# Branch gates token-major in a hybrid encoder layer, with half the gate matmuls and the retention branch placed ahead of the attention normalization

## Chip, cores and metric

The kernel runs on all 8 cores of one Trainium2 chip. Each core handles its own share of the batch (2 prompt sequences of 2048 tokens and 4 sample sequences of 32 tokens) with nothing exchanged between cores. The metric is the device time of one execution in microseconds, that of the slowest core.

## What is computed

One layer of a hybrid encoder. The part that matters here is the mixing of the two branches:

```
a = rmsnorm(h); z = a @ w_in          # columns: attention q|k|v, retention q|k|v|gate, gate_d, gate_r
o_d = rmsnorm(diff_attention(...), g_da) * (1 - lam_init)
o_r = rmsnorm(retention(...), g_rt) * silu(gr)
mix = sigmoid(gate_d) * (o_d @ w_bd) + sigmoid(gate_r) * (o_r @ w_br)
h = h + mix @ w_o
h = h + down(gelu(causal_dwconv3(f @ w_g)) * (f @ w_u)),  f = rmsnorm(h)
h = h + (p @ w_pe) * sigmoid(rmsnorm(h) @ w_pg)
```

D_MODEL is 1024, there are 4 heads of 128 in each branch, w_in is 1024 x 5632, w_bd and w_br are 512 x 1024, w_o is 1024 x 1024. The two gates are each 1024 columns of w_in, from column 3584 (gate_d) and 4608 (gate_r).

## The kernel before, in words

The program has two phases. Phase 1 (`p1_tile`) computes everything up to `h + mix @ w_o` and stores it to a DRAM buffer (h1p, h1s); phase 2 computes the feed-forward part and the last line from it. Both go over 33 tiles of 128 tokens: first one sample tile (4 sequences of 32 tokens with a cache of 4096 keys each), then 2 sequences of 16 prompt tiles, i = 0 to 15. A prompt tile attends to i + 1 blocks of keys. There is a barrier behind the sample tile and between the phases.

The order of work is the order in which the program text calls the scheduler `S`. It appends each operation to the queue of its engine, and each engine runs its queue strictly in that order; across engines only semaphores order the work. `S.mm` (L146) and `S.tr` (L150) go to TensorE (PE), `S.act` (L153) and `S.cp("act")` (L163) to ScalarE (ACT), `S.tt` (L156) to VectorE (DVE) or GpSimd (POOL) by its first argument, `S.red` (L168), `S.ts` (L159) and `S.recip` (L171) to DVE, `S.dma` (L141) to a DMA queue. So in the profile most instructions bear the line of a helper, and one tells them apart by their tiles.

One tile of phase 1 runs as follows.

1. ACT squares the input rows xt into `junk`, which is the memory of mixT, to get the row norm; DVE scales (a_bf, which is the memory of oT); PE transposes; DVE writes aT, the transposed normalized input. ACT loads a table for Sqrt.
2. PE projects with w_in in chunks of 512 columns (`zchunk`, output token-major: aT is the stationary operand), banks 6, 7, 2, 3, 4, 5 of PSUM. QK norms, rotary and transposes follow. Chunk 6 gives the retention gate, ACT applies Silu (sg).
3. Attention: scores go to banks 6 and 7, ACT takes Exp (PT), PE multiplies with V into banks 2 to 5 (one per head; the two softmax maps and their sums).
4. Normalization of attention: DVE takes the reciprocal of the sums from PSUM and multiplies the two maps (tA, tB, both shown as T); POOL adds them to od (the memory of vrow); ACT squares; DVE reduces; ACT takes Sqrt in `rms_rstd`; DVE scales; POOL multiplies by the gain and writes od_bf.
5. Retention: PE computes ktT x qtT into bank b1 (four matmuls); DVE applies the decay mask and writes attb; PE computes attb x vr_bf and qtT x state into bank b2; ACT squares, DVE reduces, ACT takes Sqrt, DVE scales into tA; POOL multiplies by the gain (T) and by sg, writing or_bf. PE computes the update of the state, DVE adds it to Sst, POOL scales Sst and casts it to Sbf (the trace shows both as ARENA). For the sample tile there are four such updates, and eight DVE multiplications of masks (qm, km) ahead of attb.
6. PE transposes od_bf and or_bf (four each) into one bank, ACT copies it to oT.
7. Mixing, in two halves r of 512 output features, with the features on the partitions: 32 matmuls of 128 columns for gate_d into bank 2, 32 for gate_r into bank 3, 16 for w_bd into bank 4, 16 for w_br into bank 5. ACT takes the two sigmoids (sgd in krow, sgr in vrow), DVE multiplies (tA, tB), POOL adds and writes half r of mixT. The output is already transposed as w_o needs it.
8. PE multiplies mixT by w_o, two halves of 8 matmuls of 512 columns. DVE adds to xt, and a DMA writes it to h1p. The weights stay in SBUF for the whole phase.

The order on each queue around the change comes from the text: step 4 stands ahead of step 5, so on DVE the mask attb follows the whole normalization, and on POOL od and od_bf stand ahead of the retention products and the state.

Of the kernel before, what the change touches and what calls it, by code (L numbers as in the profile page):

```python
# [8 lines left out]
F32, BF16 = mybir.dt.float32, mybir.dt.bfloat16  # L9
AF = mybir.ActivationFunctionType  # L10
ALU = mybir.AluOpType
# [167 lines left out]
V_GQ, V_GK, V_L, V_GDA, V_GRT, NV = 0, 64, 128, 384, 512, 640  # L179


def build(ntp=16, do_sample=True, do_p2=True):
# [27 lines left out]
    with ExitStack() as es:  # L210
        S = Sched(nc, es)
        PS = es.enter_context(nc.psum_tensor("PS", [128, 4096], F32))

        def bank(k):
            return PS[:, k * 512:(k + 1) * 512]

        def bankb(k):
            return PS[:, k * 512:(k + 1) * 512].bitcast(BF16)

        def pb(k):  # L220
            return ("ps", k)
# [3 lines left out]
        def gp():  # L225
            gpc[0] ^= 1
            return gpc[0]

        def sbt(st, name, shape, dt):
            return st.enter_context(nc.sbuf_tensor(name, list(shape), dt))  # L230
# [13 lines left out]
        def rms_rstd(ss_ap, n, dim, tagr, tagw, tmp_ap, out_ap):  # L244
            S.ts("dve", tmp_ap, ss_ap, 1.0 / dim, EPS, ALU.mult, ALU.add, reads=[tagr], writes=[tagw + "_a"])
            S.act(tmp_ap, tmp_ap, AF.Sqrt, reads=[tagw + "_a"], writes=[tagw + "_b"])
            S.recip(out_ap, tmp_ap, reads=[tagw + "_b"], writes=[tagw])

        with ExitStack() as e1:
# [4 lines left out]
            def v4(ap):  # L254
                return ap.rearrange("p (a b) -> p a b", a=4)
# [13 lines left out]
            od = vrow_t  # L269
# [48 lines left out]
            st = sbt(e1, "st", [128, 64], F32)  # L318
            krow_t = sbt(e1, "krow", [128, 512], F32)
            krow, vrow, sgd, sgr = krow_t[:], vrow_t[:], krow_t[:], vrow_t[:]  # L320
            od_bf_t = sbt(e1, "od_bf", [128, 512], BF16)
            or_bf_t = sbt(e1, "or_bf", [128, 512], BF16)
            od_bf, or_bf, q_bf, k_bf = od_bf_t[:], or_bf_t[:], od_bf_t[:], or_bf_t[:]
            attb = sbt(e1, "attb", [128, 4, 128], BF16)
            qt_bf = attb
            kt_bf = sbt(e1, "kt_bf", [128, 4, 128], BF16)
# [28 lines left out]
            def p1_tile(kind, s, i, tix, nxt):  # L355
# [150 lines left out]
                else:  # L506
# [21 lines left out]
                    for bq in range(4 if "cache" not in _SKIP else 0):  # L528
                        for j2 in range(16):
# [38 lines left out]
                            for jj in range(2):  # L568
                                j = j2 * 2 + jj
                                for h in range(4):  # L570
                                    for m in range(2):
# [3 lines left out]
                                             reads=[("PT", pt), ("Vt", ls), ("Vtones", ls)], writes=[pb(OB[h])],  # L575
                                             sig=(jj == 1 and h == 3 and m == 1), skip_group_check=True,
                                             tile_position=(0, bq * 32))
                Ov = PS[:, 1024:3072].rearrange("p (h x) -> p h x", h=4)
                OBR = [pb(k) for k in OB]
                Osum = Ov[:, :, 0:258].rearrange("p h (m e) -> p h m e", m=2)[:, :, :, 128]  # L580
                S.recip(st[:, 32:40].rearrange("p (h m) -> p h m", h=4), Osum, reads=OBR, writes=["rec"])
                recv = st[:, 32:40].rearrange("p (h m) -> p h m", h=4)
                S.tt("dve", st[:, 40:44], recv[:, :, 1], NLAM.to_broadcast([128, 4]), ALU.mult, reads=["rec", "lam"], writes=["rec2"])
                S.tt("dve", v4(tA[:]), Ov[:, :, 0:128], recv[:, :, 0:1].to_broadcast([128, 4, 128]), ALU.mult,
                     reads=OBR + ["rec"], writes=["tA"])
                S.tt("dve", v4(tB[:]), Ov[:, :, 129:257], st[:, 40:44].unsqueeze(2).to_broadcast([128, 4, 128]), ALU.mult,
                     reads=OBR + ["rec2"], writes=["tB"])
                S.tt("pool", od[:], tA[:], tB[:], ALU.add, reads=["tA", "tB"], writes=["vrow"])
                S.act(tC[:], od[:], AF.Square, reads=["vrow"], writes=["tC0", "tC1"])
                S.red("dve", st[:, 44:48], v4(tC[:]), reads=["tC0", "tC1"], writes=["ss4"])  # L590
                rms_rstd(st[:, 44:48], 4, 128, "ss4", "r4", st[:, 48:52], st[:, 52:56])
                S.tt("dve", v4(tA[:]), v4(od[:]), st[:, 52:56].unsqueeze(2).to_broadcast([128, 4, 128]), ALU.mult,
                     reads=["vrow", "r4"], writes=["tA"])
                S.tt("pool", v4(od_bf[:]), v4(tA[:]), gs[:, V_GDA:V_GDA + 128].unsqueeze(1).to_broadcast([128, 4, 128]), ALU.mult,
                     reads=["tA", "gs"], writes=["od_bf"])

                nsq = 4 if samp else 1
                first = samp or i == 0
                gam = cst_sb[:, C_GAM + (4 if samp else 0):C_GAM + (4 if samp else 0) + 4]
# [57 lines left out]
                elif i == 15:  # L657
                    S.dma("sp", rp[s].rearrange("h d e -> d h e"), Sst[:, 0], "rpo", reads=["Sst"])

                b = gp()  # L660
                for h in range(4):
                    S.tr(bankb(b)[:, h * 128:(h + 1) * 128], od_bf[:, h * 128:(h + 1) * 128], idb[:],
# [2 lines left out]
                    S.tr(bankb(b)[:, 512 + h * 128:512 + (h + 1) * 128], or_bf[:, h * 128:(h + 1) * 128], idb[:],  # L665
                         reads=["or_bf", "idb"], writes=[pb(b)], sig=(h == 3))
                S.cp("act", oT[:].rearrange("p k t -> p (k t)"), bankb(b)[:, 0:1024], reads=[pb(b)], writes=["oT"])
                for r in range(2):
                    for f in range(4):
                        fc = r * 4 + f  # L670
                        for k in range(8):
                            S.mm(bank(2)[:, f * 128:(f + 1) * 128], w_in_sb[:, k, 3584 + fc * 128:3584 + (fc + 1) * 128], aT[:, k, :],
                                 k == 0, k == 7, reads=["aT", W_IN[k]], writes=[pb(2)], sig=(k == 7 and f == 3))
                    for f in range(4):
                        fc = r * 4 + f
                        for k in range(8):
                            S.mm(bank(3)[:, f * 128:(f + 1) * 128], w_in_sb[:, k, 4608 + fc * 128:4608 + (fc + 1) * 128], aT[:, k, :],
                                 k == 0, k == 7, reads=["aT", W_IN[k]], writes=[pb(3)], sig=(k == 7 and f == 3))
                    for f in range(4):
                        fc = r * 4 + f  # L680
                        for k in range(4):
                            S.mm(bank(4)[:, f * 128:(f + 1) * 128], w_bd_sb[:, k, fc * 128:(fc + 1) * 128], oT[:, k, :],
                                 k == 0, k == 3, reads=["oT", "w_bd"], writes=[pb(4)], sig=(k == 3 and f == 3))
                    for f in range(4):
                        fc = r * 4 + f
                        for k in range(4):
                            S.mm(bank(5)[:, f * 128:(f + 1) * 128], w_br_sb[:, k, fc * 128:(fc + 1) * 128], oT[:, 4 + k, :],
                                 k == 0, k == 3, reads=["oT", "w_br"], writes=[pb(5)], sig=(k == 3 and f == 3))
                    S.act(sgd[:], bank(2), AF.Sigmoid, reads=[pb(2)], writes=["krow"])
                    S.act(sgr[:], bank(3), AF.Sigmoid, reads=[pb(3)], writes=["vrow"])  # L690
                    S.tt("dve", tA[:], bank(4), sgd[:], ALU.mult, reads=[pb(4), "krow"], writes=["tA"])
                    S.tt("dve", tB[:], bank(5), sgr[:], ALU.mult, reads=[pb(5), "vrow"], writes=["tB"])
                    S.tt("pool", mixT[:, r * 4:(r + 1) * 4, :].rearrange("p k t -> p (k t)"), tA[:], tB[:], ALU.add,
                         reads=["tA", "tB"], writes=[("mixT", r)])
                for n in range(2):
                    b = gp()
                    for fc in range(8):
# [384 lines left out]
```

How the kernel before makes its waits and increments, by code:

```python
            def run(name, e, tail=False):  # L109
                for waits, fn, inc in ops[name]:
                    for sem, val in waits:
                        e.wait_ge(sem, val)
                    ins = fn(e)
                    if inc is not None:
                        ins.then_inc(inc[0], inc[1])
                if tail:
                    for sem, val in final:
                        e.wait_ge(sem, val)
```

## Time and profile before

| | us |
|---|---|
| median of the runs (2 runs, 5451.67 and 5584.55) | 5518.11 |
| the profiled execution, its own time | 5461.89 |
| its span on the slowest core (core 6) | 5460.3 |
| spans of the 8 cores | 5443.7 to 5460.3 |

The profiled execution was taken by the hardware profiler, and the rows below are those of core 6. The span runs from the first to the last instruction. PE is TensorE's matmuls and PEld its weight loads, which overlap them. PEclk is the granted clock of TensorE, as a share of full speed; a matmul of 128 columns shows 219 ns at full clock and 311 to 314 ns at the lower one, but back to back their starts are much closer than that, since they are pipelined. Phase 1 reaches from the start to about 3465 us, its prompt tiles from 637 us.

### The profile page before, as it was taken

To read this page: it belongs to the slowest core of one execution; us is meant where nothing else is said; L and a number is where in the kernel's file an instruction comes from. 1 tells how busy PE (TensorE), PEld (TensorE's weight loads), DVE (VectorE), ACT (ScalarE), POOL (GpSimd) and SP (SyncE) were. 2 spreads that over 40 slices of the span, in tenths; PEclk is the share of its full clock that TensorE was granted. 3 is DMA by queue.
4 is the path that set the end of the run, shared out by engine and by line. 5 is a ranking of instruction groups with operands and counts; after the bars stand their busy time and mean duration, and the time that the engine had idled before them with its cause. 6 is when DMAs were issued, how large, how long until landed. Compare 5 with 4: busy or idle time off the path is not lost.

```text
span 5460.3 us, 84782 instructions; the slowest of 8 cores (5443.7 to 5460.3 us)
## 1 busy us (share of the span) xinstructions
PE 3269.2 (60%) x32614; PEld 2410.9 (44%) x32778; DVE 1515.5 (28%) x3332; ACT 1978.3 (36%) x3362; POOL 820.2 (15%) x927
## 2 busy tenths in 40 slices
PE   1455455565656554555556565257777777777776
PEld 0444334343444443343434444235655555555654
DVE  1000222222212122222222121024444444444443
ACT  0222222323333432223233333124555554454544
POOL 0333222111111112111111111100000000000000
PEclk9655677777777777777777777678888888888888
DMA  8666200000000000000000000630000000000000
GB/s 139 82 78 76 47 26 13 26 24 15 26 13 22 17 16 26 26 22 17 26 13 26 14 22 12 108 55 26 18 26 18 26 18 20 24 18 26 18 26 17
DMA packets 151566, 172.64 MB, mean 32 GB/s; under 512 B 87480, under 2 KB 115780, under 8 KB 150144
## 3 DMA queue, kind: packets, MB, share of 16 engines
q0 software_dynamic: 101824, 72.07, 9.8%
q1 hardware_dynamic: 49344, 95.15, 5.3%
q8 instruction: 264, 4.33, 0.3%
q14 instruction: 134, 1.10, 0.1%
HBM read 185.63 MB, written 53.61 MB: 44 GB/s over the span
## 4 chain that ended last, share of the span: by engine, by line
PE 39%; ACT 17%; issue 13%; DVE 13%; DMA 8%; POOL 7%; another core or an unknown queue 2%; DVEq 1%; ACTq 0%; POOLq 0%; SPq 0%
PE PS L146 37%; DMA ARENA<-cv 5%; ACT L153 5%; DVE C L869 4%; ACT C L153 3%; POOL T L156 3%; ACT PT L153 3%; PE PS L150 2%; DVE T L156 2%; DVE st L168 1%; DMA w_g_sb<-w_g 1%; ACT T L153 1%; DMA sg<-cst 1%; POOL ARENA L141 1%
## 5 line engine op out<-in xcount | busy, mean ns | idle before, releaser
L153 ACT ACT_TABLE_LOAD x426 | 546.6, 1283 | 757.0 <-DVE st L159 306.1
L869 DVE SCALAR_TENSOR_TENSOR C<-Gt,cw_sb,C 128x128 f32<-128x128 f32 x1452 | 480.4, 390 | 299.0 <-ACT C L153 291.1
L146 PE MATMUL PS<-fT,w_g_sb 128*128 128x128 bf16 x5808 | 456.3, 250 | 169.6 <-DMA w_g_sb<-w_g 69.5
L146 PE MATMUL PS<-w_in_sb,aT 128*128 128x512 bf16 x1815 | 525.9, 456 | 50.5 <-DVE aT L156 48.8
L146 PE MATMUL PS<-ARENA,PT 128*128 128x129 bf16 (+1 forms) x3208 | 365.9, 262 | 299.4 <-ACT PT L153 188.6
L146 PEld LDWEIGHTS PS<-fT,w_g_sb 128*128 128x128 bf16 x5808 | 431.5, 115 | 193.4 <-issue 178.3
L146 PE MATMUL PS<-w_d_sb,hhT 128*128 128x512 bf16 x1419 | 374.5, 423 | 123.5 <-DVE hhT L156 118.6
L153 ACT ACTIVATE PT<-PS 128x512 bf16<-128x512 f32 (+1 forms) x642 | 355.2, 575 | 236.8 <-PE PS L146 232.7
L146 PEld LDWEIGHTS PS<-ARENA,PT 128*128 128x128 bf16 (+1 forms) x3208 | 258.0, 117 | 362.0 <-issue 352.3
L146 PE MATMUL PS<-mixT,ARENA 128*128 128x128 bf16 (+1 forms) x3208 | 330.3, 224 | 83.6 <-ACT ARENA L163 83.6
L146 PE MATMUL PS<-fT,w_u_sb 128*128 128x128 bf16 x5808 | 369.9, 223 | 1.5 <-DVE hhT L156 1.4
L146 PEld LDWEIGHTS PS<-w_in_sb,aT 128*128 128x128 bf16 x1848 | 206.3, 114 | 339.4 <-issue 197.8
L146 PEld LDWEIGHTS PS<-fT,w_u_sb 128*128 128x128 bf16 x5808 | 347.3, 100 | 2.1 <-issue 2.1
L171 DVE RECIPROCAL st<-PS 128x8 f32<-128x8 f32 x33 | 6.9, 208 | 1190.7 <-PE PS L146 1190.7
L156 POOL TENSOR_TENSOR yt<-yt,ht 128x512 f32<-128x512 f32 x66 | 87.1, 1319 | 1544.7 <-DVE yt L156 1504.7
L146 PE MATMUL PS<-aT,w_in_sb 128*128 128x128 bf16 x4224 | 309.9, 247 | 0.0
L146 PEld LDWEIGHTS PS<-aT,w_in_sb 128*128 128x128 bf16 x4224 | 303.6, 114 | 0.0
L146 PEld LDWEIGHTS PS<-w_d_sb,hhT 128*128 128x128 bf16 x1452 | 148.4, 106 | 340.7 <-issue 221.4
L153 ACT ACTIVATE C<-PS,cw_sb 128x128 f32<-128x128 f32 x726 | 277.2, 470 | 0.0
L146 PEld LDWEIGHTS PS<-mixT,ARENA 128*128 128x128 bf16 x3208 | 224.4, 109 | 114.0 <-issue 113.0
L163 ACT COPY Gt<-PS 128x512 f32<-128x512 f32 x198 | 107.6, 543 | 372.7 <-PE PS L146 241.4
L150 PE MATMUL PS<-idb,f_bf 128*128 128x128 bf16 x528 | 58.2, 277 | 276.6 <-DVE f_bf L915 141.5
(138 smaller groups left out, 4171.3 us busy)
## 6 DMA issues: line engine op xcount, KB each, us to landing
xt<-xp SPq DMA_DIRECT2D x32, 512.0 KB, 3.3
ARENA<-ck POOLq DMA_DIRECT2D x64, 256.0 KB, 4.6
ARENA<-cv POOLq DMA_DIRECT2D x128, 128.0 KB, 4.1
h1p<-xt SPq DMA_DIRECT2D x32, 512.0 KB, 2.6
ht<-h1p SPq DMA_DIRECT2D x32, 512.0 KB, 5.0
yp<-yt SPq DMA_DIRECT2D x32, 512.0 KB, 3.6
w_in_sb<-w_in POOLq DMA_DIRECT2D x8, 1408.0 KB, 46.8
kp<-krow SPq DMA_DIRECT2D x32, 256.0 KB, 2.1
```

Of the source, the lines that this page charges most:

```text
L141: self.op(q, lambda e: e.dma_start(out=out, in_=in_), reads, writes, dma_key=key)
L146: self.op("pe", lambda e: e.matmul(out, lhsT, rhs, start=start, stop=stop, **kw), reads, writes, sig=sig)
L150: self.op("pe", lambda e: e.transpose(out, in_, ident), reads, writes, sig=sig)
L153: self.op("act", lambda e: e.activation(out, in_, func, **kw), reads, writes)
L156: self.op(eng, lambda e: e.tensor_tensor(out, in0, in1, op), reads, writes)
L163: self.op(eng, lambda e: e.copy(out, in_), reads, writes)
L168: self.op(eng, lambda e: e.tensor_reduce(out, in_, AX.X, ALU.add), reads, writes)
L171: self.op("dve", lambda e: e.reciprocal(out, in_), reads, writes)
L869: S.op(eng, lambda e, acc=accs[f], t=taps[f][j], cc=cc, j=j: e.scalar_tensor_tensor(acc, t, cw_sb[:, j, cc:cc + 1], acc, ALU.mult, ALU.add ...
```

## The change

- Steps 4 and 5 change places: the normalization of attention (its instructions on DVE, POOL and ACT are the same) is issued behind the whole retention step, the update of the state and its DMAs included.
- Where it stood, directly behind attention, 16 matmuls of 512 columns compute the first 512 columns of both gates into banks 6 and 7. aT is now the stationary operand and w_in the moving one, so the output is token-major.
- In the mixing loop half n = 0 uses these. For n = 1 16 such matmuls into banks 2 and 3 stand ahead of w_bd and w_br. w_bd and w_br too are now token-major, 4 matmuls of 512 columns each per half in place of 16 of 128.
- POOL adds the halves of mix, now token-major, into mix_bf, which shares its memory with od_bf and or_bf (one tile OB2). 8 transposes on PE and one copy on ACT then make mixT, ahead of w_o.

```diff
@@ -318,9 +318,10 @@
-            od_bf_t = sbt(e1, "od_bf", [128, 512], BF16)
-            or_bf_t = sbt(e1, "or_bf", [128, 512], BF16)
-            od_bf, or_bf, q_bf, k_bf = od_bf_t[:], or_bf_t[:], od_bf_t[:], or_bf_t[:]
+            OB2 = sbt(e1, "OB2", [128, 1024], BF16)
+            od_bf, or_bf = OB2[:, 0:512], OB2[:, 512:1024]
+            q_bf, k_bf = od_bf, or_bf
+            mix_bf = OB2[:]
@@ -575,25 +576,10 @@
-                Ov = PS[:, 1024:3072].rearrange("p (h x) -> p h x", h=4)
-                OBR = [pb(k) for k in OB]
...
-                S.tt("pool", v4(od_bf[:]), v4(tA[:]), gs[:, V_GDA:V_GDA + 128].unsqueeze(1).to_broadcast([128, 4, 128]), ALU.mult,
-                     reads=["tA", "gs"], writes=["od_bf"])
-
+                for gb_, goff in ((6, 3584), (7, 4608)):
+                    for k in range(8):
+                        S.mm(bank(gb_), aT[:, k, :], w_in_sb[:, k, goff:goff + 512], k == 0, k == 7,
+                             reads=["aT", W_IN[k]], writes=[pb(gb_)])
                 nsq = 4 if samp else 1
@@ -657,6 +643,25 @@
+                Ov = PS[:, 1024:3072].rearrange("p (h x) -> p h x", h=4)
+                OBR = [pb(k) for k in OB]
...
+                S.tt("pool", v4(od_bf[:]), v4(tA[:]), gs[:, V_GDA:V_GDA + 128].unsqueeze(1).to_broadcast([128, 4, 128]), ALU.mult,
+                     reads=["tA", "gs"], writes=["od_bf"])
@@ -665,33 +670,30 @@
-                for r in range(2):
-                    for f in range(4):
-                        fc = r * 4 + f
-                        for k in range(8):
-                            S.mm(bank(2)[:, f * 128:(f + 1) * 128], w_in_sb[:, k, 3584 + fc * 128:3584 + (fc + 1) * 128], aT[:, k, :],
-                                 k == 0, k == 7, reads=["aT", W_IN[k]], writes=[pb(2)], sig=(k == 7 and f == 3))
...
-                    S.tt("pool", mixT[:, r * 4:(r + 1) * 4, :].rearrange("p k t -> p (k t)"), tA[:], tB[:], ALU.add,
-                         reads=["tA", "tB"], writes=[("mixT", r)])
+                for n in range(2):
+                    gd_, gr_ = (6, 7) if n == 0 else (2, 3)
+                    if n == 1:
+                        for gb_, goff in ((gd_, 3584 + 512), (gr_, 4608 + 512)):
+                            for k in range(8):
+                                S.mm(bank(gb_), aT[:, k, :], w_in_sb[:, k, goff:goff + 512], k == 0, k == 7,
+                                     reads=["aT", W_IN[k]], writes=[pb(gb_)])
+                    for k in range(4):
+                        S.mm(bank(4), oT[:, k, :], w_bd_sb[:, k, n * 512:(n + 1) * 512], k == 0, k == 3,
+                             reads=["oT", "w_bd"], writes=[pb(4)])
+                    for k in range(4):
+                        S.mm(bank(5), oT[:, 4 + k, :], w_br_sb[:, k, n * 512:(n + 1) * 512], k == 0, k == 3,
+                             reads=["oT", "w_br"], writes=[pb(5)])
+                    S.act(sgd[:], bank(gd_), AF.Sigmoid, reads=[pb(gd_)], writes=["krow"])
+                    S.act(sgr[:], bank(gr_), AF.Sigmoid, reads=[pb(gr_)], writes=["vrow"])
                     S.tt("dve", tA[:], bank(4), sgd[:], ALU.mult, reads=[pb(4), "krow"], writes=["tA"])
                     S.tt("dve", tB[:], bank(5), sgr[:], ALU.mult, reads=[pb(5), "vrow"], writes=["tB"])
+                    S.tt("pool", mix_bf[:, n * 512:(n + 1) * 512], tA[:], tB[:], ALU.add,
+                         reads=["tA", "tB"], writes=[("od_bf", "or_bf")[n]])
+                b = gp()
+                for fc in range(8):
+                    S.tr(bankb(b)[:, fc * 128:(fc + 1) * 128], mix_bf[:, fc * 128:(fc + 1) * 128], idb[:],
+                         reads=["od_bf", "or_bf", "idb"], writes=[pb(b)], sig=(fc == 7))
+                S.cp("act", mixT[:].rearrange("p k t -> p (k t)"), bankb(b)[:, 0:1024], reads=[pb(b)], writes=MX)
```

The 19 lines that are cut out under the first "..." are the normalization of step 4; they are added word for word at the second. The third cut holds the narrow matmuls for gate_r, w_bd and w_br, of the same form as those for gate_d that are shown, and the two sigmoids.

## Rows read from the trace of the kernel before

**Rows 1.** The page: busy time by engine, chain that ended last by engine

```profile
PE 3269.2 (60%) x32614; PEld 2410.9 (44%) x32778; DVE 1515.5 (28%) x3332; ACT 1978.3 (36%) x3362; POOL 820.2 (15%) x927
...
PE 39%; ACT 17%; issue 13%; DVE 13%; DMA 8%; POOL 7%; another core or an unknown queue 2%; DVEq 1%; ACTq 0%; POOLq 0%; SPq 0%
```

**Rows 2.** Tiles aT and attb, all 33 tiles: duration ns min/median/max; waits in us, times

```profile
L146 PE MATMUL PS<-aT,w_in_sb 128*128 128x128 bf16 x4224 | 309.9, 247 | 0.0
...
L146 PE MATMUL PS<-aT,w_in_sb x4224: 219/219/314, 615.2 to 3453.3; 128*128 128x128 bf16 x192
...
who waited for it (us, times):
  PE PS L146: 278.1, 33
```

**Rows 3.** Windows, last prompt tile: length, PE, PEld, DVE, ACT, POOL busy us, clock

```profile
3426.56:3442.97 16.41, 2.81 (x26) 2.26 (x24) 6.22 (x14) 2.92 (x6) 5.88 (x5) 0.58 0.00 0
3442.97:3460.96 17.99, 15.93 (x207) 13.60 (x205) 3.67 (x6) 4.66 (x6) 3.31 (x4) 0.90 0.06 16
```

**Rows 4.** Timeline, second sequence, i = 14, first stretch: start, us, engine, operation, [idle before]

```profile
3326.18 0.21 DVE L171 RECIPROCAL st<-PS 128x8 f32<-128x8 f32 x1 [33.47 <-PE PS L146]
...
3328.06 1.26 POOL L156 TENSOR_TENSOR vrow<-T 128x512 f32<-128x512 f32 x1 [36.14 <-DVE T L156]
...
3331.24 1.28 ACT L153 ACT_TABLE_LOAD   x1 [1.14 <-DVE st L159]
...
3333.73 0.68 DVE L156 TENSOR_TENSOR attb<-PS,cst_sb 128x512 bf16<-128x512 f32 x1
3334.02 1.27 POOL L156 TENSOR_TENSOR od_bf<-T,gs 128x512 bf16<-128x512 f32 x1 [4.70 <-DVE T L156]
...
3334.56 0.27 PE L146 MATMUL PS<-vr_bf,attb 128*128 128x128 bf16 x1 [8.26 <-DVE attb L156]
...
3335.73 0.60 ACT L153 ACTIVATE T<-PS 128x512 f32<-128x512 f32 x1 [2.99 <-PE PS L146]
...
3338.14 0.69 DVE L156 TENSOR_TENSOR T<-PS,st 128x512 f32<-128x512 f32 x1 [0.17 <-DVE st L171]
...
3339.04 1.26 POOL L156 TENSOR_TENSOR T<-T,gs 128x512 f32<-128x512 f32 x1 [3.75 <-DVE T L156]
3340.51 1.26 POOL L156 TENSOR_TENSOR or_bf<-T,sg 128x512 bf16<-128x512 f32 x1 [0.20 <-POOL T L156]
3341.73 1.04 POOL L156 TENSOR_TENSOR ARENA<-ARENA,cst_sb 128x512 f32<-128x512 f32 x1
...
3341.91 0.58 PE L150 MATMUL PS<-idb,or_bf 128*128 128x128 bf16 x4 [2.35 <-POOL or_bf L156]
...
3342.59 1.01 ACT L163 COPY oT<-PS 128x1024 bf16<-128x1024 bf16 x1 [4.90 <-PE PS L150]
3342.96 0.61 POOL L165 CAST ARENA<-ARENA 128x512 bf16<-128x512 f32 x1 [0.19 <-POOL ARENA L156]
```

**Rows 5.** The same timeline, second stretch

```profile
3342.30 6.18 PE L146 MATMUL PS<-aT,w_in_sb 128*128 128x128 bf16 x64
...
3348.32 1.06 PE L146 MATMUL PS<-oT,w_bd_sb 128*128 128x128 bf16 x16
...
3349.21 1.06 PE L146 MATMUL PS<-oT,w_br_sb 128*128 128x128 bf16 x16
...
3355.68 0.81 PE L146 MATMUL PS<-w_o_sb,mixT 128*128 128x512 bf16 x3
...
3358.11 2.75 PE L146 MATMUL PS<-w_o_sb,mixT 128*128 128x512 bf16 x12 [1.62 <-POOL mixT L156]
...
3360.96 1.06 ACT L153 ACTIVATE mixT<-xt 128x1024 bf16<-128x1024 f32 x1 [6.32 <-PE PS L146]
```

**Rows 6.** Timeline, first prompt tile (i = 0), in attention

```profile
677.86 0.27 PE L146 MATMUL PS<-ARENA,PT 128*128 128x129 bf16 x2 [2.79 <-ACT PT L153]
...
678.29 0.31 PE L146 MATMUL PS<-DL,idb 128*128 128x128 bf16 x1
```

More of the change, by code:

```diff
@@ L577, in p1_tile @@
                                              tile_position=(0, bq * 32))
-                Ov = PS[:, 1024:3072].rearrange("p (h x) -> p h x", h=4)
-                OBR = [pb(k) for k in OB]
[L580 to L593, printed above, removed]
-                S.tt("pool", v4(od_bf[:]), v4(tA[:]), gs[:, V_GDA:V_GDA + 128].unsqueeze(1).to_broadcast([128, 4, 128]), ALU.mult,
-                     reads=["tA", "gs"], writes=["od_bf"])
+                for gb_, goff in ((6, 3584), (7, 4608)):
+                    for k in range(8):
+                        S.mm(bank(gb_), aT[:, k, :], w_in_sb[:, k, goff:goff + 512], k == 0, k == 7,
+                             reads=["aT", W_IN[k]], writes=[pb(gb_)])
                 nsq = 4 if samp else 1
@@ L658, in p1_tile @@
                     S.dma("sp", rp[s].rearrange("h d e -> d h e"), Sst[:, 0], "rpo", reads=["Sst"])
+                Ov = PS[:, 1024:3072].rearrange("p (h x) -> p h x", h=4)
+                OBR = [pb(k) for k in OB]
+                Osum = Ov[:, :, 0:258].rearrange("p h (m e) -> p h m e", m=2)[:, :, :, 128]
+                S.recip(st[:, 32:40].rearrange("p (h m) -> p h m", h=4), Osum, reads=OBR, writes=["rec"])
+                recv = st[:, 32:40].rearrange("p (h m) -> p h m", h=4)
+                S.tt("dve", st[:, 40:44], recv[:, :, 1], NLAM.to_broadcast([128, 4]), ALU.mult, reads=["rec", "lam"], writes=["rec2"])
+                S.tt("dve", v4(tA[:]), Ov[:, :, 0:128], recv[:, :, 0:1].to_broadcast([128, 4, 128]), ALU.mult,
+                     reads=OBR + ["rec"], writes=["tA"])
+                S.tt("dve", v4(tB[:]), Ov[:, :, 129:257], st[:, 40:44].unsqueeze(2).to_broadcast([128, 4, 128]), ALU.mult,
+                     reads=OBR + ["rec2"], writes=["tB"])
+                S.tt("pool", od[:], tA[:], tB[:], ALU.add, reads=["tA", "tB"], writes=["vrow"])
+                S.act(tC[:], od[:], AF.Square, reads=["vrow"], writes=["tC0", "tC1"])
+                S.red("dve", st[:, 44:48], v4(tC[:]), reads=["tC0", "tC1"], writes=["ss4"])
+                rms_rstd(st[:, 44:48], 4, 128, "ss4", "r4", st[:, 48:52], st[:, 52:56])
+                S.tt("dve", v4(tA[:]), v4(od[:]), st[:, 52:56].unsqueeze(2).to_broadcast([128, 4, 128]), ALU.mult,
+                     reads=["vrow", "r4"], writes=["tA"])
+                S.tt("pool", v4(od_bf[:]), v4(tA[:]), gs[:, V_GDA:V_GDA + 128].unsqueeze(1).to_broadcast([128, 4, 128]), ALU.mult,
+                     reads=["tA", "gs"], writes=["od_bf"])
                 b = gp()
@@ L667, in p1_tile @@
                 S.cp("act", oT[:].rearrange("p k t -> p (k t)"), bankb(b)[:, 0:1024], reads=[pb(b)], writes=["oT"])
-                for r in range(2):
-                    for f in range(4):
-                        fc = r * 4 + f
-                        for k in range(8):
-                            S.mm(bank(2)[:, f * 128:(f + 1) * 128], w_in_sb[:, k, 3584 + fc * 128:3584 + (fc + 1) * 128], aT[:, k, :],
-                                 k == 0, k == 7, reads=["aT", W_IN[k]], writes=[pb(2)], sig=(k == 7 and f == 3))
[L674 to L690, printed above, removed]
```

## The prediction

> **What bounds the kernel now.** I read the page first [rows 1]: no engine is full (PE 60%), and the chain that ended last is made of PE 39%, ACT 17%, issue and DVE 13% each. So this is a kernel of chains, in which each engine waits for another, and a change is worth what it does to the chain of one tile. The share of PE's work that the change touches is small: the 4224 gate matmuls take 309.9 us [rows 2].
>
> Then I took one prompt tile apart by its timeline, the one of row block i = 14 in the second sequence (it is tile 32 of 33), and count from P = 3326.18, the start of the DVE reciprocal that releases when the last P@V matmul of attention is done. The tile has two stretches after P. The windows view shows the same two for the tile behind it [rows 3]: 16.41 us in which PE is busy 2.81 us at a granted clock of 0.58, and 17.99 us in which it is busy 15.93 us at 0.90. The first is bounded by a chain over DVE, POOL and ACT, the second by PE.
>
> First stretch, P to P+16.41 [rows 4]. DVE, in program order, does the differential-attention normalization first: POOL adds at +1.88, ACT loads the Sqrt table at +5.06, and only then DVE comes to the retention mask (attb) at +7.55. PE had its score matmul b1 done about P and sits idle 8.26 us for attb; over all 33 tiles that idle is 278.1 us [rows 2], 8.4 us each. Retention follows: ACT's Square +9.55, DVE's scaling +11.96, two POOL operations (+12.86, +14.33), transposes of or_bf +15.73, ACT's copy of oT +16.41. The POOL work for od_bf and its transposes, and the state update on POOL (+15.55, +16.78), lie beside this chain.
>
> Second stretch, to +34.78, when ACT can square the next tile [rows 5]. PE starts the first 64 gate matmuls at +16.12, beside the oT copy, and comes to w_bd at +22.14; then w_br, 64 gates, w_bd, w_br, DVE and POOL, and 12 matmuls of w_o at +31.93. The next tile begins only when w_o is done, because its Square writes the buffer of mixT. Both stretches are therefore on the path, in every tile.
>
> **The change, part by part.** A narrow matmul (128 columns) costs 55.6 ns from start to start at the full clock: 16 w_bd take 0.89 us, 3349.21 minus 3348.32. A wide one (512) costs about 214 ns: 12 of w_o in 2.75 us, of which the last shows 0.38. At the lower level of 1.2 GHz they take twice that, 107 and 427 ns. So four narrow and one wide are alike: 222 against 214 ns. The 48 wide matmuls in place of 192 narrow ones save 48 times 8 ns, 0.4 us a tile. What they cost depends on the clock they meet: the gates' mean of 247 ns between 219 (2.4 GHz) and 314 (1.2 GHz) [rows 2] says that 30% of the 128 gates of a tile, 38, run at 1.2 GHz, that is for 4.0 us after PE took up steady work.
>
> The Trainium skill (TensorE: Matmul & The Clock Gate, Back-to-back issue gap) speaks for the wide form: in a sustained stream of weight loads and matmuls about 81 ns for 128 columns and 131 ns for 512. By it the 48 wide matmuls would save 48 times 193 ns, 9.3 us a tile. The rows above show 55.6 and 214 ns in just such streams, so I keep to the rows.
>
> (a) *Gates n = 0 ahead.* 16 wide matmuls stand in PE's queue between the last P@V and b1. At the full clock, which attention has in a long tile, that is 16 x 0.214 = 3.4 us; in a short tile, where it ends at 1.2 GHz, up to 6.8. I take 3.4. They don't fill PE's idle time as they seem to, for DVE's queue is turned round as well: its first instruction after attention is now attb, which waits for b1, which waits for the gates. b1 starts at P+3.1, attb at +3.6. The 8.26 us that they were to fill is gone, because what caused it, the normalization ahead of attb, has moved.
>
> (b) *Retention first.* attb to Square is 2.0 us in the row; PE is still warm, so 0.4 less: Square +5.2. From Square to DVE's scaling 2.41 us, plus the Sqrt table load of 1.28 that this chain now meets first: +8.9. POOL follows +9.8 and +11.3 (end 12.5), state scaling +12.5, cast of the state +13.7 to +14.3.
>
> (c) *Normalization behind it.* POOL's queue is passed too. The attention sum on POOL was alone at +1.88; it now stands behind four POOL operations and starts at +14.4. DVE's part (reciprocal, two multiplies) hides behind them: tB must wait for or_bf, +12.6, and is ready at +13.3. From that sum to the transposes: 5.96 (sum to od_bf in the rows) less the table load, 4.7, plus 1.4 from a POOL multiply to the transposes behind it: +20.5. Now all 8 transposes are late, not 4: 1.1 us at 1.2 GHz. The oT copy starts at +21.6, where it was +16.41: 5.2 us late. In short: 3.4 for the gates, 1.3 for od_bf on POOL, which lay beside the chain, 0.4 for four transposes, and the remainder for the state update on POOL against the little saved at b2.
>
> (d) *Behind oT.* w_bd and w_br n = 0 start at +22.7 and have nothing before them to bring the clock up: 8 at 427 ns, +26.2. Gates n = 1: 0.6 us more at 1.2 GHz, then 14 or 15 at 214 ns, +29.9; w_bd, w_br n = 1 to +31.7. DVE's last multiply +32.0, POOL +32.85 (0.9 behind it, as 3338.14 to 3339.04). Sigmoids and their table load come earlier than before and hide behind w_bd.
>
> (e) *Transposing mix.* POOL to transposes 1.4 (+34.25), 8 transposes 0.6 to 1.1, copy 1.0 and the step to PE 0.1: w_o starts at +36.0. The 4 w_o matmuls that ran ahead of the last half of mix (rows 5 have 3 of them) now wait too. 16 x 0.214 and 0.28 behind: next tile at +39.7, against +34.78: +4.9 us.
>
> (f) *The clock under w_o.* PE idles 2.35 us, works half a microsecond, idles 1.1 more. Nearest rows: after 1.62 us idle w_o ran at 2.4 GHz throughout [rows 5]; after 2.79 us idle in attention of the first prompt tile the clock fell within 0.5 us (a score matmul of 0.31 us, as at 1.2 GHz) [rows 6]. So w_o costs between nothing more and 3.4 us more. It is nearest to the second row; but the fall may come late, and I take 1.4 of the 3.4.
>
> Sum per tile +6.3 (ends 4.0, if a few hundred ns go each way, and 8.6). Sample tile: the qm and km masks and the load of the state come off its chain, four serial state updates go onto it ahead of the sum; about the same +5, so I count 33 alike. Phase 2 is not touched. 33 x 6.3 = 208 us on the profiled execution of 5461.89 us (span 5460.3): **5670 us**. That execution lies 56 us under the given median of 5518.11, which is of two runs that differ by 133; I forecast for executions like the profiled one.
>
> **Rivals.** *A, the gates hide after all.* Place: PE's idle 8.3 us in front of attb [rows 4]. If the turned-round queues are no longer than the old chain, oT still starts at P+16.4, and w_bd at +17.5 instead of +22.14. Then the same tail of 18.1 us gives +34.5, or +32.5 if the clock stays up: 0 to -2.3 us a tile, 5386 to 5462 us. For it: the idle time is real. Against it: two in-order queues, PE's and POOL's. It decides where attb starts more than about 5 us earlier than P+3.6 plus what POOL holds back, which a wait for b1 excludes. This is the case on the other side.
>
> *B, wide matmuls are far cheaper per column than narrow ones.* If one cost 111 ns, 48 x 111 = 5.3 us a tile would come back: +1.0, 5495 us. By the figures of the Trainium skill (TensorE: Matmul & The Clock Gate, Back-to-back issue gap) 9.3 us would come back: -3.0 a tile, 5363 us. Against it: 214 ns in rows 5, with weight loads in between. I give it 0.04.
>
> *C, part of the queueing overlaps.* The order costs less than I sum (POOL's state update slips behind, the clock rises sooner): +2 to +3.2 a tile, 5528 to 5567 us.
>
> *D, low clock throughout.* w_o wholly at 1.2 GHz, gates n = 0 too in the short tiles, and the next projection longer cold: +8.7 to +11, 5749 to 5825 us. For it: the first stretch is now longer and idler.
>
> **How the numbers follow.** Forecast (+4.0 to +8.6, 5594 to 5746) 0.78; A 0.05; B 0.04; C 0.05; D 0.08. Leaving out A, B, half of C and the upper part of D leaves less than 2 in 10 outside 5570 to 5770. Slower by over 2% (above 5571) is the forecast and D, 0.86; faster by over 2% (below 5353), which about is what a measurement of this kernel tells from no change, needs A and B together: 0.03; within 2%: 0.11.
>
> **What would show it.** Right: attb starts 3 to 4 us after the last P@V instead of over 7; the Sqrt table load stands in the retention chain; the POOL sum into vrow starts right behind the state cast; ACT's oT copy comes at P+21 to 22; PE then runs w_bd at 1.2 GHz; the 16 w_o matmuls wait for ACT's copy of mixT; phase 1 grows by about 200 us and phase 2 not at all. Wrong: an oT copy at or before P+17, or wide gate matmuls much under 214 ns apart, or POOL's sum ahead of the state update.

## Result: 5% slower, the forecast direction, and more than the forecast size

| | before | changed |
|---|---|---|
| median, us | 5522.15 (10 runs) | 5792.46 (12 runs) |
| ratio, changed to before | 1 | 1.0513, 95% interval 1.0466 to 1.0561 |
| profiled execution, core 6, us | 5460.3 | 5733.5 |
| of it phase 1, us (to the last w_o) | 3460.7 | 3728.1 |

The forecast was 5670 us, range 5570 to 5770; the median lies outside. Some executions of either kernel show a lower clock on one die or both and take longer: the medians contain them, the ratio leaves them out, and the profiled one of the changed kernel shows it on cores 0 to 3, so its trace is read on core 6, the core of the rows of before:

```profile
core 3: 5802.2 us, clock 0.709
core 4: 5733.2 us, clock 0.762
core 5: 5741.3 us, clock 0.761
core 6: 5733.5 us, clock 0.762
```

Core 6 grew by 273 us: phase 1 by 267, the rest 6 in phase 2, which is the same code. So 273 is to be held against my 208.

The timeline of the same tile (second sequence, i = 14) on core 6 of the changed kernel, columns as in [rows 4]. Its last P@V matmul ends at 3577.26; P, in the count of the prediction, is 3577.37 (0.11 us later, as before):

```profile
3577.32 3.40 PE L146 MATMUL PS<-w_in_sb,aT 128*128 128x512 bf16 x15
3580.56 0.39 PE L146 MATMUL PS<-qtT,ktT 128*128 128x128 bf16 x4
3581.12 0.69 DVE L156 TENSOR_TENSOR attb<-PS,cst_sb 128x512 bf16<-128x512 f32 x1 [36.97 <-PE PS L146]
...
3584.51 1.28 ACT L153 ACT_TABLE_LOAD   x1 [1.14 <-DVE st L159]
...
3588.82 1.26 POOL L156 TENSOR_TENSOR OB<-T,sg 128x512 bf16<-128x512 f32 x1 [0.27 <-DVE st L156]
3590.04 1.04 POOL L156 TENSOR_TENSOR ARENA<-ARENA,cst_sb 128x512 f32<-128x512 f32 x1
...
3591.27 0.61 POOL L165 CAST ARENA<-ARENA 128x512 bf16<-128x512 f32 x1 [0.19 <-POOL ARENA L156]
3591.84 1.26 POOL L156 TENSOR_TENSOR vrow<-T 128x512 f32<-128x512 f32 x1
...
3596.46 1.26 POOL L156 TENSOR_TENSOR OB<-T,gs 128x512 bf16<-128x512 f32 x1 [3.36 <-DVE T L156]
3598.17 1.01 PE L150 MATMUL PS<-idb,OB 128*128 128x128 bf16 x8 [15.38 <-POOL OB L156]
3599.27 1.01 ACT L163 COPY oT<-PS 128x1024 bf16<-128x1024 bf16 x1 [4.03 <-PE PS L150]
...
3600.53 1.87 PE L146 MATMUL PS<-w_bd_sb,oT 128*128 128x512 bf16 x4 [1.35 <-ACT oT L163]
...
3607.29 1.03 PE L146 MATMUL PS<-w_bd_sb,oT 128*128 128x512 bf16 x4
...
3611.67 0.61 PE L150 MATMUL PS<-idb,OB 128*128 128x128 bf16 x8 [2.49 <-POOL OB L156]
3612.37 1.01 ACT L163 COPY mixT<-PS 128x1024 bf16<-128x1024 bf16 x1 [4.11 <-PE PS L150]
3613.53 5.30 PE L146 MATMUL PS<-w_o_sb,mixT 128*128 128x512 bf16 x16 [1.25 <-ACT mixT L163]
...
3618.92 1.06 ACT L153 ACTIVATE mixT<-xt 128x1024 bf16<-128x1024 f32 x1 [5.54 <-PE PS L146]
```

To be seen: the gates end where b1 begins (3580.56), and attb follows b1. PE's idle time has not been filled; it has moved from 8.26 us ahead of attb [rows 4] to 15.38 us ahead of the oT transposes. POOL starts the attention sum into vrow as its cast of the state ends. The 1.87 us for four w_bd matmuls, against 1.03 for the same four later, is the clock. The windows view of the two stretches behind P (columns as in [rows 3]) shows it as well. First the second stretch of the same tile before, at 0.87; then both stretches in the changed kernel, the second at 0.80:

```profile
3342.59:3360.96 18.37, 16.60 (x207) 14.27 (x205) 3.46 (x5) 4.68 (x6) 3.32 (x4) 0.87 0.01 2
```

```profile
3577.37:3599.27 21.90, 5.41 (x39) 3.09 (x38) 6.92 (x14) 2.92 (x5) 6.61 (x6) 0.71 0.00 0
3599.27:3618.92 19.65, 14.50 (x55) 5.80 (x56) 3.46 (x5) 5.59 (x7) 2.53 (x2) 0.80 0.00 1
```

One tile is not the mean. For the table I took from the timelines of all 32 prompt tiles five points each: ACT's Square of the input, the first score matmul, the end of the last P@V matmul, the start of attb, the start of the oT copy. For the last tile, which has no next Square, the end of w_o stands in. Means in us, each on one core: core 6 for before and changed, core 0 for e1 and e4, core 5 for e8, core 4 for the others. A difference taken from the table can be 0.1 off the one in the text, by rounding.

| kernel | projection | attention | P@V end to attb | attb to oT copy | oT copy to next Square | tile |
|---|---|---|---|---|---|---|
| before | 34.4 | 19.4 | 7.7 | 8.9 | 17.8 | 88.2 |
| changed | 35.2 | 19.0 | 3.9 | 18.1 | 20.6 | 96.7 |
| e1, order only | 34.6 | 19.4 | 0.4 | 18.1 | 17.5 | 90.0 |
| e2, form only | 35.1 | 19.0 | 7.7 | 8.9 | 22.1 | 92.8 |
| e3, normalization first | 35.1 | 19.0 | 7.7 | 8.9 | 20.4 | 91.1 |
| e4, half the narrow gates ahead | 34.4 | 19.4 | 7.7 | 8.8 | 15.9 | 86.3 |
| e5, all narrow gates ahead | 34.8 | 19.3 | 7.8 | 8.5 | 12.9 | 83.2 |
| e6, gates behind retention | 35.2 | 19.0 | 0.4 | 18.1 | 20.6 | 93.2 |
| e7, first wait filled | 35.1 | 19.0 | 3.9 | 17.5 | 20.2 | 95.7 |
| e8, second wait filled | 34.6 | 19.2 | 3.9 | 18.1 | 18.4 | 94.2 |
| e9, all waits filled | 34.7 | 19.2 | 3.9 | 17.6 | 16.3 | 91.7 |

The changed kernel's +8.5 us a tile are +5.4 up to the oT copy, +2.7 behind it and +0.4 in projection and attention; times 32 that is 272 us. The sample tile came out 5 us shorter on core 6 (the first prompt tile starts at 632.3 us, before at 637.3). That is within the spread of cores, 627.4 to 637.3 in the kernel before; the mean of cores 4 to 7 is 632.8 against 632.5. So the change cost the sample tile nothing that shows.

### The profile page after: what moved, and what is told of

It is laid out like the page before. It is cut to its first block, busy times and chain, and to the rows that moved or that the text cites. A ratio compares the mean times of both kernels' runs of the same rounds, so it can differ in the third digit from the quotient of the medians.

```text
span 5809.2 us, 75834 instructions; the slowest of 8 cores (5722.2 to 5809.2 us)
## 1 busy us (share of the span) xinstructions
PE 3540.7 (61%) x28061; PEld 2320.5 (40%) x28290; DVE 1523.8 (26%) x3332; ACT 2016.3 (35%) x3395; POOL 815.2 (14%) x927
## 3 DMA queue, kind: packets, MB, share of 16 engines
q8 instruction: 229, 3.75, 0.3%
## 4 chain that ended last, share of the span: by engine, by line
PE 41%; ACT 17%; issue 13%; DVE 12%; POOL 7%; DMA 7%; another core or an unknown queue 2%; DVEq 1%; ACTq 0%; POOLq 0%; SPq 0%
PE PS L146 38%; DMA ARENA<-cv 5%; ACT L153 4%; ACT C L153 4%; DVE C L871 3%; PE PS L150 3%; POOL T L156 3%; ACT PT L153 2%; POOL OB L156 2%; DVE T L156 2%; ACT mixT L163 1%; DVE st L168 1%; DMA w_g_sb<-w_g 1%; POOL ARENA L141 1%
## 5 line engine op out<-in xcount | busy, mean ns | idle before, releaser
L146 PE MATMUL PS<-w_in_sb,aT 128*128 128x512 bf16 x2776 | 818.7, 461 | 74.4 <-DVE aT L156 60.2
L146 PE MATMUL PS<-fT,w_g_sb 128*128 128x128 bf16 x5808 | 479.8, 258 | 168.4 <-DMA w_g_sb<-w_g 69.3
L146 PEld LDWEIGHTS PS<-w_in_sb,aT 128*128 128x128 bf16 x2904 | 330.9, 116 | 530.2 <-issue 409.4
L146 PEld LDWEIGHTS PS<-fT,w_g_sb 128*128 128x128 bf16 x5808 | 452.4, 118 | 195.9 <-issue 195.9
L146 PE MATMUL PS<-fT,w_u_sb 128*128 128x128 bf16 x5808 | 443.8, 247 | 1.6 <-DMA w_u_sb<-w_u 0.9
L150 PE MATMUL PS<-idb,OB 128*128 128x128 bf16 x792 | 80.7, 264 | 583.7 <-POOL OB L156 583.7
L146 PEld LDWEIGHTS PS<-fT,w_u_sb 128*128 128x128 bf16 x5808 | 419.2, 113 | 2.1 <-issue 2.1
L156 DVE TENSOR_TENSOR attb<-PS,cst_sb 128x512 bf16<-128x512 f32 x33 | 22.8, 692 | 1332.3 <-PE PS L146 1332.3
L150 PEld LDWEIGHTS PS<-idb,OB 128*128 128x128 bf16 x792 | 63.9, 118 | 614.4 <-issue 610.6
L153 ACT ACTIVATE T<-PS 128x512 f32<-128x512 f32 x99 | 59.1, 597 | 489.4 <-PE PS L146 489.2
```

Source lines behind the costliest of these rows:

```text
L146: self.op("pe", lambda e: e.matmul(out, lhsT, rhs, start=start, stop=stop, **kw), reads, writes, sig=sig)
L150: self.op("pe", lambda e: e.transpose(out, in_, ident), reads, writes, sig=sig)
L153: self.op("act", lambda e: e.activation(out, in_, func, **kw), reads, writes)
L156: self.op(eng, lambda e: e.tensor_tensor(out, in0, in1, op), reads, writes)
```

## Experiments

Two questions: is it the order of the queues (my forecast) or the token-major form; and how much of either is TensorE's clock. "Queue theory" in the expectations means that the order on DVE, POOL and PE makes the time, "form theory" that the token-major form does.

**e1, the order alone.** In the kernel before, the block of the normalization is moved behind the retention step:

```diff
-                Ov = PS[:, 1024:3072].rearrange("p (h x) -> p h x", h=4)
...
                 nsq = 4 if samp else 1
...
+                Ov = PS[:, 1024:3072].rearrange("p (h x) -> p h x", h=4)
...
                 b = gp()
```

> Kernel before with one edit: the normalization of attention stands behind the retention step; no gate matmul moves and the narrow feature-major form stays. Queue theory (the late oT copy comes from the order on DVE and POOL and from the gates ahead of b1): attb 0.4 us behind the last P@V, POOL's attention sum at about P+11.2, oT copy at P+18.5 instead of P+16.6, so about +2.0 us a tile, 33 x 2.0 = 65 us, ratio to the kernel before 1.012 (1.006 to 1.018). Form theory (the token-major form is what costs, the order is neutral): ratio 1.00, oT copy at P+16.6.

Measured 1.0061 (0.9984 to 1.0137), +1.8 us a tile, oT copy at P+18.5 to a tenth of a microsecond. The rows (second sequence, i = 14, core 0) show POOL's attention sum, which starts as the cast of the state ends, and the transposes of od_bf, which are now as late as those of or_bf:

```profile
3379.33 1.26 POOL L156 TENSOR_TENSOR vrow<-T 128x512 f32<-128x512 f32 x1
...
3385.85 0.59 PE L150 MATMUL PS<-idb,od_bf 128*128 128x128 bf16 x4 [15.57 <-POOL od_bf L156]
...
3386.23 0.63 PE L150 MATMUL PS<-idb,or_bf 128*128 128x128 bf16 x4
```

The order alone is small; the interval by itself doesn't tell it from nothing, the traces do.

**e2, the form alone.** The changed kernel with normalization first, and each half's gates where they stood:

```diff
-                    gd_, gr_ = (6, 7) if n == 0 else (2, 3)
-                    if n == 1:
...
+                    gd_, gr_ = 2, 3
+                    for gb_, goff in ((gd_, 3584 + n * 512), (gr_, 4608 + n * 512)):
```

> The changed kernel's wide token-major mixing with its 8 transposes and copy, but the order of before: normalization first, all gates behind the oT copy. Queue theory: oT copy at P+16.6 as before; the stretch behind it longer by transposes and copy of mix and by 4 w_o matmuls that no longer run early, less 0.4: +2.3 us a tile with w_o at 2.4 GHz, up to +3.8 if w_o meets 1.2 GHz; ratio 1.014 to 1.023. Form theory: it carries most of the +8.3 us a tile, ratio 1.035 or more.

Measured 1.0243 (1.017 to 1.0316), +4.6 us a tile, 4.3 of them behind the oT copy: somewhat more than the 3.8 that the queue theory allowed, and about half of the +8.3 that the form theory wanted. So neither theory holds alone: the form by itself costs 4.6, the order by itself 1.8. All w_bd and w_br matmuls ran at 2.4 GHz; w_o did not. Tile views of e2, first mixT, then oT (ns min/median/max):

```profile
L146 PE MATMUL PS<-w_o_sb,mixT x528: 376/517/634, 625.1 to 3602.4; 128*128 128x512 bf16 x176
```

```profile
L146 PE MATMUL PS<-w_bd_sb,oT x264: 379/379/379, 613.6 to 3591.0; 128*128 128x512 bf16 x132
```

**e3 and e10, normalization first again** in the changed kernel, gates of the first half still ahead:

```diff
                 for gb_, goff in ((6, 3584), (7, 4608)):
...
+                Ov = PS[:, 1024:3072].rearrange("p (h x) -> p h x", h=4)
...
                 nsq = 4 if samp else 1
```

> The changed kernel with the normalization of attention back ahead of the retention step; the wide gates of the first half stay right behind attention. Queue theory: the 3.4 us of gates now really hide in PE's idle time, because DVE does not come to attb before P+7.7; oT copy at P+16.6, 5.4 us earlier than in the changed kernel; the stretch behind it stays about 19.5 to 20.6 us. P to the next tile 36 to 37 us, +1.5 to +2.7 a tile against before: ratio 1.009 to 1.017. Form theory: the order returns nothing, ratio stays at 1.05.

> The same kernel as e3_norm_first, for an interval of its ratio on undisturbed executions. From the tile times of the first run, 91.1 us against 88.2, the ratio should be 1.017 (1.013 to 1.021); a ratio near 1.05 would say that the order of the queues returned nothing.

e3 has no interval of its own, and its tile is +2.9 us, a little above the +2.7 expected at most. e10 gave 1.0235 (1.0138 to 1.0332), and its tile was again 91.1 us. So 5.6 of the 8.5 us go back with the order, though the order alone (e1) cost 1.8: what the order costs in the changed kernel is mostly the cover that it takes from the gates. Between e2 and e3 the covered gates gain 1.7 us. e10 is the kernel of e3 once more. Its expectation for the ratio, 1.017 (1.013 to 1.021), was a little low, but 1.017 lies in the measured interval; 1.05 doesn't.

**e6, the gates behind the retention matmuls**, order as in the changed kernel:

```diff
-                for gb_, goff in ((6, 3584), (7, 4608)):
...
                 b1 = gp()
...
+                for gb_, goff in ((6, 3584), (7, 4608)):
...
                 Ov = PS[:, 1024:3072].rearrange("p (h x) -> p h x", h=4)
```

> The changed kernel with the 16 hoisted gate matmuls moved once more, behind the retention matmuls; normalization still behind retention. If the gates ahead of b1 are on the chain: attb at P+0.4 instead of P+3.9, oT copy at P+18.5 instead of P+22.0, the stretch behind it as in the changed kernel (20.6): -3.5 us a tile, ratio to the kernel before 1.028 to 1.033. If they are not: oT copy still at P+22, ratio 1.05.

Measured 1.0301 (1.0266 to 1.0335) and -3.5 us a tile, all of it between P@V and attb: the gates ahead of b1 were on the chain at their full price. With this run the +8.5 us can be laid out in steps: form +4.6 (e2), order +1.8 (e1), half of the gates moved out of the second stretch into a wait -1.4 (by difference, e6 being +5.0), and the same gates put ahead of b1 instead +3.5.

**e7, e8, e9, filling PE's waits** in the changed kernel with matmuls whose result is overwritten unread; this adds work and takes none away:

```diff
                 b = gp()
+                for k_ in range(30):
+                    S.mm(bank(b), aT[:, k_ % 8, :], w_in_sb[:, k_ % 8, 0:512], True, True,
+                         reads=["aT", W_IN[k_ % 8]], writes=[pb(b)], sig=(k_ == 30 - 1))
```

(e7 ahead of the transposes to oT; e8 10 ahead of those of mix and 4 into bank 4 behind them; e9 all, with 38 and 4 in the first place.)

> The changed kernel plus 30 wide matmuls whose result nobody reads, on PE ahead of the transposes to oT (into the bank that these overwrite), to keep TensorE busy in the 15 us in which it waits. Clock theory (the stretch behind the oT copy is longer because w_bd, w_br and the first gates run at 1.2 GHz): the filler ends at about P+18.5, before POOL is done with od_bf, so it delays nothing; w_bd and w_br show 379 ns instead of a mean of 500, the stretch oT copy to next tile falls from 20.6 to 18.0 us, ratio to the kernel before about 1.035. If the clock is not the cause: no change, 1.05, or longer if the filler is late.

> The changed kernel plus 10 unread wide matmuls ahead of the transposes of mix and 4 behind them (into a bank already read), that is in the two short waits of PE in front of w_o. Clock theory: w_o shows 379 ns instead of a mean of 514, 16 x 57% x 213 ns = 1.9 us a tile less, and the next tile's projection starts at 2.4 GHz and gives back some of the 0.8 us that the stretch from Square to attention has grown; the stretch oT copy to next tile falls from 20.6 to 18.6, ratio to the kernel before 1.033 to 1.040. If the clock is not the cause: 1.05.

> The changed kernel with unread wide matmuls in all four waits of PE behind the retention matmuls: 38 ahead of the transposes to oT (8 more than in e7_fill_first, whose filler ended 2.6 us too early), 4 during the oT copy, and the 10 and 4 of e8_fill_second. Clock theory: w_bd, w_br and w_o all show 379 ns; against the changed kernel 0.6 us less at the transposes, 1.6 at w_bd, w_br and the gates of the second half, 2.5 as in e8: -4.7 us a tile, 92.0 instead of 96.7, ratio to the kernel before 1.020 to 1.028. What is left over the kernel before is then the order of the queues and the transposes with their copy. If w_bd and w_br at 1.2 GHz cost nothing (they would, if DVE or ACT bound that stretch): as e8, 1.037 or more.

e8 came as expected: 1.0399 (1.0321 to 1.0476), 2.6 us a tile, w_o at 379 ns throughout, 16 of them in 3.61 us, and the next projection 0.6 us shorter. Tile view of e8, core 5:

```profile
L146 PE MATMUL PS<-w_o_sb,mixT x528: 376/379/379, 620.4 to 3641.3; 128*128 128x512 bf16 x176
```

e7 missed: 1.0436 (1.039 to 1.0481), 1.1 us instead of 2.6 or so. Its filler ended 2.62 us before the transposes, and the clock fell again in the middle of w_bd (core 4):

```profile
3550.79 8.02 PE L146 MATMUL PS<-w_in_sb,aT 128*128 128x512 bf16 x30 [4.44 <-DVE T L156]
...
3561.43 0.61 PE L150 MATMUL PS<-idb,OB 128*128 128x128 bf16 x8 [2.62 <-POOL OB L156]
...
3563.40 1.45 PE L146 MATMUL PS<-w_bd_sb,oT 128*128 128x512 bf16 x4 [1.36 <-ACT oT L163]
```

So it left open what w_bd at 1.2 GHz costs. e9, in which the waits at the transposes and at the copy are filled as well, has it at 2.4 GHz: 1.0194 (1.0146 to 1.0243), 5.1 us a tile less than the changed kernel, granted clock 1.00 behind the oT copy, w_bd at 379 ns (core 4):

```profile
L146 PE MATMUL PS<-w_bd_sb,oT x263: 376/379/380, 616.2 to 3559.2; 128*128 128x512 bf16 x132
```

The windows view of e9's second stretch (i = 14, core 4):

```profile
3448.86:3465.13 16.27, 14.97 (x72) 6.46 (x72) 3.36 (x5) 5.58 (x7) 2.53 (x2) 1.00 0.01 1
```

The expectation was 4.7 us less and a ratio of 1.020 to 1.028. So unread work, which can help by the clock alone, gives back an amount equal to 5.1 of the 8.5 us. That isn't a share of the change in the strict sense: the kernel before pays for a low clock too, in its first gates, and was not run with a filler.

**e4 and e5, what the hoist is worth where it is covered.** The kernel before, normalization first, feature-major, with the narrow gates of the first half (e4) ahead into banks 6 and 7; in e5 those of the second half follow behind DVE's reads of banks 2 and 3:

```diff
+                for gb_, goff in ((6, 3584), (7, 4608)):
+                    for f in range(4):
+                        fc = 0 * 4 + f
+                        for k in range(8):
+                            S.mm(bank(gb_)[:, f * 128:(f + 1) * 128], w_in_sb[:, k, goff + fc * 128:goff + (fc + 1) * 128], aT[:, k, :],
...
                 Ov = PS[:, 1024:3072].rearrange("p (h x) -> p h x", h=4)
...
+                for gb_, goff in ((2, 3584), (3, 4608)):
...
                 nsq = 4 if samp else 1
```

> Kernel before with one edit: the 64 narrow gate matmuls of the first half go right behind attention into banks 6 and 7; normalization first, feature-major, no transposes of mix. Queue theory: they hide in PE's idle time, w_bd starts 1.2 us behind the start of the oT copy instead of 5.7: -4.5 us; w_bd and w_br now run at 1.2 GHz, +1.6, and some of the gates of the second half too, +0.4: -2.5 us a tile, ratio 0.985 (0.978 to 0.995). Clock rival: with the gates gone from behind the oT copy, TensorE stays at 1.2 GHz to the end of w_o and gives all back: ratio 0.995 to 1.005.

> As e4_narrow_half_ahead, and the 64 narrow gate matmuls of the second half too go ahead, behind DVE's reads of banks 2 and 3 and ahead of b1 on PE's queue. Queue theory: PE has about 3.5 + 3.6 us of gates in an idle stretch of 8.3, so attb still starts at P+7.7 and the oT copy at P+16.6; behind it only w_bd, w_br and w_o are left: oT copy to next tile 12 to 14 us (17.8 before, 15.9 in e4), the sigmoids' table load and the chain over ACT, DVE and POOL being next to bind. Tile -3.5 to -5.5 us, ratio 0.966 to 0.979. Clock rival: with so little PE work behind the oT copy it stays at 1.2 GHz up to and through w_o and into the next tile's projection: ratio 0.985 to 0.995.

e4: 0.99 (0.9838 to 0.9963), -1.9 us a tile where -2.5 was expected. Its row is of core 0, 5373.2 us long; the cores 2 to 7 of that execution took 5420.4 to 5459.9, so the row rests on less than the others, and the ratio decides. Its clock rival, 0.995 to 1.005, is nearly out by the interval. Against e3, which hoists the same half in the wide form, e4's tile is 4.8 us shorter. e5: 0.9688 (0.9654 to 0.9722), -5.1 a tile, inside the expected 3.5 to 5.5: faster than both kernels. All 128 gates run before DVE needs b1, and attb starts at the old time (core 4, i = 14; last P@V ends 3162.01):

```profile
3161.84 7.31 PE L146 MATMUL PS<-aT,w_in_sb 128*128 128x128 bf16 x128
...
3168.99 0.39 PE L146 MATMUL PS<-qtT,ktT 128*128 128x128 bf16 x4
...
3169.66 0.68 DVE L156 TENSOR_TENSOR attb<-PS,cst_sb 128x512 bf16<-128x512 f32 x1
```

## Where the prediction was wrong, and where it was right

The mechanism of the first stretch and the steps of the second came as forecast, the sum did not. The forecast is 122 us under the median of 5792.46, and about half of that lies in each of two places.

- **The size of the change**, 62 us: 208 forecast, 270 between the two medians (273 on core 6). The step that failed is the second stretch, (d) to (f): I forecast +1.1 us a tile and the mean is +2.7. With it goes the next tile's projection, which the sum put at nothing and which grew by 0.8.
- **The number it was added to**, 60 us: I took the profiled execution of 5461.89 and not the median, which was given as 5518.11 and measured as 5522.15. The prediction said so, and for executions like the profiled one it holds: 1.0513 times 5460.3 is 5740 us, inside the range. On the given median the same 208 would have made 5726.

**(a) to (c), the first stretch: right.** In tile i = 14 attb came at P+3.75 (forecast +3.6), ACT's table load in the retention chain, POOL's attention sum at +14.5 (+14.4), the transposes at +20.8 (+20.5), the oT copy at +21.9 (+21.6). Over all tiles it is 5.4 us late, forecast 5.2. e6 confirms 3.4 for the gates with 3.5, e1 the remaining 1.8 to 1.9. How these 1.9 divide between POOL's four operations, od_bf and the transposes I only worked out; no run takes one of them alone.

**Matmul price: right.** 15 wide gates in 3.40 us, the last showing 0.38, are 3.02 / 14 = 216 ns; 128 narrow ones in 7.31 us are 56 ns each (e5). Rival B is out, and with it the 131 ns for 512 columns of the Trainium skill (TensorE: Matmul & The Clock Gate, Back-to-back issue gap): these streams have a weight load for each matmul and show 216. The same section's price for an isolated gap, N / 2.4 + 2.5 ns, is what they do show.

**(d) to (f), the second stretch: the steps right, the sum too small.** For i = 14 the forecast had w_bd at +22.7, second w_bd +29.9, transposes of mix +34.25, w_o +36.0; measured +23.2, +29.9, +34.3, +36.2. In this one tile the stretch grew by 1.3 us (19.65 against 18.37), close to the 1.1. That closeness is partly luck, because the tile is among the cheaper ones. In the mean of the tiles it grew by 2.7. The 1.6 too little are made up so:

- The tile taken as the standard, 0.5: in the kernel before, i = 14 has 18.4 us behind the oT copy, the mean is 17.8.
- Step (f), w_o's clock, 0.4: "I take 1.4 of the 3.4". From the first start to the last end the 16 take 5.4 us in the mean, against 3.61 at 379 ns throughout (e8), so 1.8. Their mean duration says the same: 514 ns, between 379 at 2.4 GHz and the 631 of most w_o matmuls at 1.2, is 54% at the low level, 16 x 0.213 x 0.54 = 1.8. e8 gives back 2.2 behind the oT copy, the rest of it in gates and transposes.
- Step (d), the gates of the second half, 0.4: the second w_bd starts 8.7 us behind the oT copy in the mean, where 8.3 was forecast and i = 14 has 8.0. More of these gates than I allowed ran at 1.2 GHz.
- Step (e), the transposes of mix, 0.1 to 0.2: 0.78 us in the mean, 0.61 in i = 14. About 0.1 is left over.

A tile of the first sequence, i = 8, in which the last three come together (its oT copy starts at 1432.69, so the stretch is 21.9 us), and the w_o of the next tile, i = 9, which ran at 2.4 GHz behind a wait of the same length:

```profile
1441.96 1.03 PE L146 MATMUL PS<-w_bd_sb,oT 128*128 128x512 bf16 x4
...
1446.34 0.86 PE L150 MATMUL PS<-idb,OB 128*128 128x128 bf16 x8 [2.49 <-POOL OB L156]
...
1448.44 6.03 PE L146 MATMUL PS<-w_o_sb,mixT 128*128 128x512 bf16 x16 [1.25 <-ACT mixT L163]
...
1547.99 3.61 PE L146 MATMUL PS<-w_o_sb,mixT 128*128 128x512 bf16 x16 [1.25 <-ACT mixT L163]
```

**A term that I did not have at all:** the clock carried over into the next tile's projection, +0.8 us, with attention 0.4 shorter. e8, which changes nothing ahead of w_o but its two waits, puts the projection at 34.6, near the 34.4 of before. I had put this into rival D alone, with a chance of 0.08. D was right about the projection and wrong about the short tiles: the gates ahead of b1 cost no more there (3.9 us from P@V to attb in the mean, as in i = 14).

In all, 6.3 became 8.5: 1.6 behind the oT copy, 0.2 ahead of it, and 0.4 from projection and attention together. The sample tile, counted at 6.3 like the others, cost nothing that shows, so 32 tiles count and not 33.

**Rival A** was wrong for the changed kernel and right about the chance that was missed. With the normalization first (e3) the gates do hide. But e3 is still 2.9 us a tile slower than before, as the form has its own price. In e2 it is 4.6 us: 1.7 of low clock in w_o (5.3 us for the 16, against 3.6), 0.3 from projection and attention, and the remaining 2.6 for transposes, copy and the four late w_o matmuls, where the expectation of e2 had 2.3. No run takes these three apart.

## What to carry to other kernels

A hoisted block of matmuls is hidden only if the instruction that ended the idle time still comes late for another reason; if the same edit removes that reason, the block stands on the chain at full price. So move the work into the gap and leave the queues that make the gap alone, and choose a form whose output needs no step of its own behind it: that version (e5, with all of the gates hoisted) gained 3% where the changed kernel lost 5. For the size, take the mean of a stretch over all tiles, and ask of each new wait of TensorE at which clock the work behind it, the next tile's too, will run.

## What the hardware showed that I had not expected

- A filler of 8 us that ended 2.62 us before the next work kept the clock up only into the middle of w_bd (e7); with the waits at the transposes and at the copy filled as well it stayed at 2.4 GHz to the end of the tile (e9, granted clock 1.00), and unread matmuls made the program 3% faster than the same one without them.
- Behind waits of 2.49 and 1.25 us, with 0.61 to 1.01 us of transposes between them, 54% of w_o ran at 1.2 GHz in the mean, though in 4 of the 32 tiles none did (3.61 us for the 16, as at 1547.99). One wait of 1.62 us had left all of w_o at 2.4 in the kernel before [rows 5]. So the mean over tiles is the number to go by here, and a single tile is not.
